# Reordering the VectorE and ScalarE work around the gate chunks, and swapping the PSUM banks of keys, values and queries, in a two-layer encoder step

**Profiler page.** One profiled execution on the slowest core, in us unless ns is written; L12 is line 12 of the kernel. 1 busy time (PEld: TensorE's weight loads), 2 busy tenths in 40 slices (PEclk: granted clock), 3 DMA queues, 4 the chain that ended last, 5 costly groups with the idle time before them and its releaser, 6 DMA issues.

```text
span 1528.2 us, 23055 instructions
## 1 busy us (share of the span) xinstructions
PE 1464.2 (96%) x7942; PEld 1284.1 (84%) x7942; DVE 1211.9 (79%) x1448; ACT 1007.7 (66%) x1271; POOL 34.9 (2%) x62
## 2 busy tenths in 40 slices
PE   6999999997979899999999999999999999999985
PEld 5999999997968788888888888888888888888774
DVE  6645455457784689989999999999989999998886
ACT  5423333355674677877877877787787777787772
POOL 2000000000000000000000000000000000000000
PEclk9999999998999999999999999999999999999998
DMA  9343344434321699999999999999999999999921
GB/s 345 139 166 137 143 160 142 161 136 169 125 91 56 223 377 385 358 398 385 353 401 381 374 389 378 372 389 378 373 385 381 387 378 374 379 372 397 374 109 35
DMA packets 66819, 437.59 MB, mean 286 GB/s; under 512 B 8483, under 2 KB 12195, under 8 KB 15696
## 3 DMA queue, kind: packets, MB, share of 16 engines
q1 hardware_dynamic: 63584, 426.77, 72.4%
q0 software_dynamic: 2768, 9.89, 2.5%
q10 hardware_dynamic: 416, 0.26, 0.1%
HBM read 428.11 MB, written 8.77 MB: 286 GB/s over the span
## 4 chain that ended last, share of the span: by engine, by line
PE 88%; DVE 5%; ACT 2%; issue 1%; DVEq 0%; POOL 0%; ACTq 0%
PE PS L688 85%; PE PS L1018 2%; DVE s_Sl L1091 1%; DVE s_rstd L1100 1%; PE PS L983 0%; DVE s_G L1255 0%; ACT s_G L528 0%; DVE s_G L1258 0%; ACT s_Sh L419 0%; PE PS L908 0%; DVE s_Al L1104 0%; DVE s_xT L1259 0%; DVE s_hT L1125 0%; DVE s_st L1314 0%; PE PS L1043 0%
## 5 line engine op out<-in xcount | busy, mean ns | idle before, releaser
L1091 DVE TENSOR_TENSOR s_Sl<-s_raw,s_Sh 128x1024 fp32r<-128x1024 f32 x798 | 938.9, 1221 | 139.2 <-ACT s_Sh L419 136.4
L419 ACT ACTIVATE s_Sh<-s_raw 128x1024 fp32r<-128x1024 f32 x798 | 800.0, 1053 | 224.0 <-PE PS L688 223.2
L688 PE MATMUL PS<-s_Sh,s_Ah 128*128 128x512 f32 x1344 | 529.5, 394 | 1.2 <-DVE s_Al L1096 1.2
L688 PE MATMUL PS<-s_Sh,s_Al 128*128 128x512 f32 x1344 | 523.8, 390 | 0.0
L688 PE MATMUL PS<-s_Sl,s_Ah 128*128 128x512 f32 x1344 | 523.2, 389 | 0.0
L688 PE MATMUL PS<-s_Ah,s_Sh 128*128 128x320 f32 x1008 | 318.9, 316 | 19.6 <-DVE s_G L1255 9.3
L688 PE MATMUL PS<-s_Al,s_Sh 128*128 128x320 f32 x1008 | 315.5, 313 | 0.0
L688 PE MATMUL PS<-s_Ah,s_Sl 128*128 128x320 f32 x1008 | 315.4, 313 | 0.0
L688 PEld LDWEIGHTS PS<-s_Sh,s_Al 128*128 128x128 f32 x1344 | 252.2, 188 | 53.1
L688 PEld LDWEIGHTS PS<-s_Sh,s_Ah 128*128 128x128 f32 x1344 | 252.4, 188 | 52.1 <-issue 1.4
L688 PEld LDWEIGHTS PS<-s_Sl,s_Ah 128*128 128x128 f32 x1344 | 252.6, 188 | 50.5
(11 more groups left out here) (189 smaller groups left out, 582.2 us busy)
## 6 DMA issues: line engine op xcount, KB each, us to landing
s_raw<-in_w_moe SPq DMA_DIRECT2D x336, 1024.0 KB, 6.2
s_raw<-in_w_trunk SPq DMA_DIRECT2D x63, 1024.0 KB, 4.8
y_dram<-s_G POOLq DMA_DIRECT2D x3, 512.0 KB, 4.0
s_xT<-in_xT SPq DMA_DIRECT2D x2, 640.0 KB, 11.9
out_yT<-s_hT SPq DMA_DIRECT2D x4, 320.0 KB, 2.4
s_G<-in_x_rows SPq DMA_DIRECT2D x2, 512.0 KB, 5.7
rows_dram<-s_G SPq DMA_DIRECT2D x2, 512.0 KB, 2.8
s_G<-y_dram SPq DMA_DIRECT2D x2, 512.0 KB, 8.5
```

Of the source, the lines that this page charges most:

```text
L419: nc.scalar.activation(Sh[:, q % NSPL, o:o + UNIT // 2], raw[:, q % NRAW, o:o + UNIT // 2], ACT.Copy).then_inc(hi_ready, 1)
L688: return nc.tensor.matmul(out, w, m, start=start, stop=stop, **kw)
L1091: last = nc.vector.tensor_tensor(Sl[:, q % NSPL, o:o + UNIT // 2], raw[:, q % NRAW, o:o + UNIT // 2], Sh[:, q % NSPL, o:o + UNIT // 2].bit ...
```

**Starting point.**

- time, median of 3 runs: 1527.67 us (1527.2 to 1529.04)
- the profiled execution: 1529.96 us; span 1528.2 us
- PE (matmul) busy: 1464.2 us, 96%
- DVE (VectorE) busy: 1211.9 us, 79%
- ACT (ScalarE) busy: 1007.7 us, 66%
- chain that ended last, by engine: PE 88%, DVE 5%, ACT 2%, issue 1%

**Computes.**

```python
for i in range(DEPTH):
    h = _rmsnorm(x, g_mix[i])
    if i < N_A:
        x = x + _pool_mixer(h, pool_prev[i], pool_mask, w_pool[i], pool_scale[i])
    else:
        q = (h @ w_q[j] + b_q[j]).reshape(b, t, N_KV_HEADS, GROUP, HEAD_DIM)
        o = _swa_prompt(q, kk, vv, sinks[j])          # or _swa_sample
        x = x + o @ w_o[j]
    h = _rmsnorm(x, g_ffn[i])
    x = x + (_swiglu(h, ...) if i % 2 == 0 else _moe(h, ...))
    e_ple = p[i] @ w_ple_proj[i]
    gate = jax.nn.sigmoid(_rmsnorm(x, g_ple[i]) @ w_ple_gate[i])
    x = x + gate * e_ple
    if i == N_A - 1:
        kv_in = _rmsnorm(x, g_kv)
        k = kv_in @ w_k + b_k
        v = kv_in @ w_v + b_v
return _rmsnorm(x, g_final), ...
```

**Change tried.** In both gate phases VectorE scales chunk c before it multiplies and adds chunk c - 1, so that the sigmoid of one chunk runs beside the work on its neighbour; the splits that stood between (`lo(q + 4)` ahead of the loop, the next two units inside it) and the table loads are put at other places in the lists. Keys and values go to banks 0 to 3 and queries to banks 4 to 7 (before: the other way round, partly), so TensorE waits for four scaled gate chunks instead of eight ahead of the key and value product. The masks are written after the transposed values are copied. In attention the split of unit Q_O + 2 moves behind the loop, and `probabilities(0)` moves ahead of `query_scaled(3)`. At the start of the dense SwiGLU one norm matmul and one split move ahead. After the last expert one split moves behind the scatter's additions, and half of the scatter waits for half of its operand.

```diff
-QBANK = (0, 2, 6, 4)
+QBANK = (4, 6, 4, 6)
-STATB = {1: 7, 2: 7, 3: 2, 4: 7, 5: 7, 6: 7}
+STATB = {1: 7, 2: 7, 3: 7, 4: 7, 5: 7, 6: 7}
@@ -471,13 +471,15 @@
                 o = GUOFF[d]
                 nc.scalar.activation(view(Ah, o, 2 * T), src, ACT.Copy).then_inc(gh_ready, 1)
 
-            def six_units(i):
-                for j in range(6):
+            def six_units(i, j0=0):
+                for j in range(j0, 6):
                     if j % 2 == 0:
                         silu(i, j // 2)
                     hi(Q_UP + j + NSPL, i)
 
-            six_units(0)
+            hi(Q_UP + NSPL)
+            silu(0, 0)
+            six_units(0, 1)
             with act.Fori(1, 4) as i:
                 six_units(i)
             silu(0, 12)
@@ -514,33 +516,33 @@
                     high_g(s, g, k, c, c + 1)
                     if not layer:
                         embedding(0, q, c)
-                table(ACT.Sqrt)
                 if ahead:
                     hi(q + 2, r)
                 squares(k, 0, KC)
+                table(ACT.Sqrt)
                 if ahead:
                     hi(q + 3, r)
                 hi(q + 4, r)
                 root(k)
-                for u in range(4):
-                    for c in (2 * u, 2 * u + 1):
-                        act.wait_ge(gsc_ready, KC * layer + c + 1)
-                        nc.scalar.activation(sig[:, c % 2, :], sig[:, c % 2, :], ACT.Sigmoid).then_inc(sig_ready, 1)
-                    if u == 3:
-                        table(ACT.Sqrt)
-                    if layer and u:
-                        squares(k + 1, 2 * u - 2, 2 * u)
-                    if ahead and u in (1, 2):
-                        high_g(3, G_KV, 3, 2 * u - 2, min(2 * u, 3))
-                        hi(q + 4 + u, r)
+                for c in range(KC):
+                    act.wait_ge(gsc_ready, KC * layer + c + 1)
+                    nc.scalar.activation(sig[:, c % 2, :], sig[:, c % 2, :], ACT.Sigmoid).then_inc(sig_ready, 1)
+                    if ahead and c in (3, 5):
+                        hi(q + 5 + (c - 3) // 2, r)
+                    if ahead and c >= 5:
+                        high_g(3, G_KV, 3, c - 5, c - 4)
+                    if layer and c >= 2:
+                        squares(k + 1, c - 2, c - 1)
                 if layer:
                     squares(k + 1, KC - 2, KC)
+                    table(ACT.Sqrt)
                     root(k + 1)
 
             gate_phase(0, 2, 2, G_PLE0, Q_PROJ, 0, True)
             act.wait_ge(unit_done, Q_PROJ + 5)
             high_g(3, G_KV, 3, 3, KC)
             squares(3, 0, KC)
+            table(ACT.Sqrt)
             hi(Q_GATE + 6)
             for c in range(KC):
                 if c == KC - 1:
@@ -569,7 +571,8 @@
                 act.wait_ge(qs_ready, u + 1)
                 for c in (2 * u, 2 * u + 1):
                     nc.scalar.activation(qT[:, c, :], hT[:, 4 + 2 * (u % 2) + c % 2, :], ACT.Identity, bias=vec[:, B_Q, c:c + 1]).then_inc(q_ready, 1)
-                hi(Q_Q + u + 3)
+                if u < 3:
+                    hi(Q_Q + u + 3)
 
             def exps(j):
 
@@ -607,6 +610,7 @@
                 if j:
                     high_o(j - 1)
             high_o(KC - 1)
+            hi(Q_O + 2)
             table(ACT.Sqrt)
             hi(Q_O + 3)
             for u in range(4):
@@ -765,6 +769,8 @@
 
                 w = [tuple(unit(q + n, KC)) for n in range(len(banks))]
                 for k in range(KC):
+                    if s == 1 and k == KC - 1:
+                        norm(1)
                     pe.wait_ge(hl_ready, KC * s + k + 1)
                     for (wh, wl), bank in zip(w, banks):
                         for f in range(2):
@@ -776,7 +782,6 @@
 
             pe.wait_ge(x_ready, 4)
             chunk_by_chunk(Q_UP, (0, 2), 1)
-            norm(1)
             for j in range(2, 6):
                 up_unit(j)
             with pe.Fori(1, 4) as i:
@@ -836,13 +841,15 @@
                             pe.wait_ge(std_ready, k + 1)
                         pe.wait_ge(eple_ready, KC * layer + order.index(c) + 1)
                         dense(PS[:, c, 0:T], wh, wl, f, Ah3, Al3, (hl_ready, KC * s)).then_inc(unit_done if f else half_done, 1)
-                pe.wait_ge(gsc_ready, KC * (layer + 1))
                 if layer:
+                    pe.wait_ge(gsc_ready, KC * 2)
                     norm(k + 1)
 
             gate_phase(0, 2, 2, Q_PROJ, 0)
 
-            chunk_by_chunk(Q_K, (4, 6), 3, kv_left)
+            pe.wait_ge(gsc_ready, 4)
+            chunk_by_chunk(Q_K, (0, 2), 3, kv_left)
+            pe.wait_ge(gsc_ready, KC)
             norm(3)
 
             def scores(j):
@@ -883,8 +890,8 @@
                     pe.wait_ge(v_ready, 3)
                 if u == 1:
                     pe.wait_ge(std_ready, 4)
-                if u == 2:
-                    pe.wait_ge(kvs_ready, 2)
+                if u >= 2:
+                    pe.wait_ge(qs_ready, u - 1)
                 wh, wl = unit(Q_Q + u, KC)
                 for f in range(2):
                     dense(PS[:, QBANK[u] + f, 0:T], wh, wl, f, Ah3, Al3, (hl_ready, 4 * KC)).then_inc(unit_done if f else half_done, 1)
@@ -895,12 +902,14 @@
                         n = TS if t == 2 else P
                         for a in range(2):
                             o = 256 * (t % 2) + P * a
-                            last = nc.tensor.transpose(PS[0:n, 4 + t // 2, o:o + P], vT[:, a, P * t:P * t + n], ident[:, :])
+                            last = nc.tensor.transpose(PS[0:n, t // 2, o:o + P], vT[:, a, P * t:P * t + n], ident[:, :])
                     last.then_inc(vt_done, 1)
             def transposed(j):
                 for n in range(2):
 
                     pe.wait_ge(p_ready, 2 * j + n + 1)
+                    if j == 0:
+                        pe.wait_ge(qs_ready, n + 3)
                     if j:
                         pe.wait_ge(pT_ready, 2 * j + n - 1)
                     for blk in range(4):
@@ -1065,9 +1074,11 @@
             turn(lambda k: m * (NE * k) + (NE - 1) * k, True)
             end = m * (NE * RND) + (NE - 1) * RND
             pe.wait_ge(PT_ready, 1)
-            pe.wait_ge(yl_ready, 2)
+            pe.wait_ge(yl_ready, 1)
             pe.wait_ge(y_added, KC)
             for c in range(KC):
+                if c == KC // 2:
+                    pe.wait_ge(yl_ready, 2)
                 o = slice(P * c, P * c + P)
                 mm(PS[:, c, 0:T], ysh[:, o], PT[:, :], True, False)
                 mm(PS[:, c, 0:T], ysl[:, o], PT[:, :], False, True).then_inc(scat_done, 1)
@@ -1194,15 +1205,17 @@
                 v.wait_ge(unit_done, r * 6 + (Q_UP + 2 * b + 1))
                 nc.vector.tensor_tensor(gmt, PS[:, bank:bank + 2, 0:T], rstd2, ALU.mult).then_inc(gm_ready, 1)
 
-            def six_units(i, at):
-                for j in range(6):
+            def six_units(i, at, j0=0):
+                for j in range(j0, 6):
                     if j % 2:
                         glu_dense(i, j // 2, at(j // 2))
                     else:
                         gate_scaled(i, j // 2)
                     lo(Q_UP + j + NSPL, i)
 
-            six_units(0, lambda b: view(G, 2 * T * b, 2 * T, 2))
+            lo(Q_UP + NSPL)
+            gate_scaled(0, 0)
+            six_units(0, j0=1, at=lambda b: view(G, 2 * T * b, 2 * T, 2))
             with v.Fori(1, 4) as i:
                 six_units(i, lambda b: G[:, bass.ds(i * (6 * T) + 2 * T * b, 2 * T)].rearrange("p (k n) -> p k n", k=2))
 
@@ -1246,26 +1259,27 @@
                 if ahead:
                     lo(q + 3, r)
                 norm(k)
-                lo(q + 4, r)
-                for c in range(KC):
-                    if c % 2:
-                        v.wait_ge(unit_done, r * NRAW + (q + 2 + c // 2))
-                    else:
-                        v.wait_ge(half_done, 12 * layer + c // 2 + 1)
-                    nc.vector.tensor_tensor(sig[:, c % 2, :], PS[:, c, 0:T], rstd[:, :], ALU.mult).then_inc(gsc_ready, 1)
-                    v.wait_ge(eple_ready, KC * layer + ORDS[layer].index(c) + 1)
-                    v.wait_ge(sig_ready, KC * layer + c + 1)
-                    link(nc.vector.tensor_tensor(gtm[:, c % 2, :], sig[:, c % 2, :], ep3s[layer][:, c, :], ALU.mult))
-                    nc.vector.tensor_tensor(xT[:, c, :], xT[:, c, :], gtm[:, c % 2, :], ALU.add).then_inc(x_ready, 1)
-                    if ahead:
-                        if 4 <= c <= 6:
-                            low_g(3, G_KV, c - 4)
-                        if c in (4, 5):
-                            lo(q + 1 + c, r)
-                    elif c % 2 and c > 1:
-                        for d in (c - 3, c - 2):
-                            if d:
-                                added(k + 1, d)
+                for c in range(KC + 1):
+                    if c < KC:
+                        if c % 2:
+                            v.wait_ge(unit_done, r * NRAW + (q + 2 + c // 2))
```

(45 more changed lines are left out.)

**Estimate beforehand.** Most of the span was taken as TensorE's own dense and expert work, unchanged in length; its waits for VectorE could be won. Terms 7.5 + 3 + 5.5 + 3.5 + 2 + 2 = 23.5 us, less 2 allowed, gave 1506 us, range 1500 to 1513.

**Outcome.** The kernel now needs 1.6% less time.

The changed kernel took 1502.93 us (median of 4 runs, 1501.17 to 1505.93) against 1528.36 us for the kernel before it (4 runs, 1527.2 to 1530.05): 25.4 us less, a ratio of 0.9835 with a 95% interval of 0.9815 to 0.9855. The span of its profiled execution is 1502.2 us (before 1528.2).

A forecast was written before the change was run, and what follows sets the result against it.

The forecast's parts named there:

- new small waits: Anywhere in the changed kernel: an allowance of 2 us taken off the summed gain of 23.5 us.
- First gate phase: Ahead of keys and values: pipelined chunks and only four scaled chunks needed bring back 7.5 us of TensorE's wait.
- The clock behind the idle time: The 146 matmuls after the first gate phase: about 147 ns each instead of 168, another 3 us.
- Attention: Ahead of the first probabilities: the 2.36 us split leaves the path and TensorE's wait of 6.1 shrinks by 5.5 us.
- Later masks: Query stage: later masks, with the split order, could make scores wait; part of the way to a slower kernel, no separate size.
- Last gate phase: At the last norm: only three or four chunk steps remain after TensorE's chunks, so the 8.4 us wait shrinks by about 3.5.
- Early dense wait: Early in the dense layer: of TensorE's 2.1 us wait for VectorE, 2 us are won.
- Split behind the last expert: Behind the last expert: gain bounded by the split's 2.36 us, taken as 2 us.
- The way to the other side: Query-stage scores wait and the transfer-paced expert stream gives back the earlier start: about 1530 us; chance of slower 0.02.

**Why the prediction was right, and which steps of it missed.**

The main cause of the 25.4 us by which the kernel became faster (1528.4 to 1502.9 us) is VectorE's order of work in the two gate phases. Before, it scaled a chunk, waited for ScalarE's sigmoid, multiplied and added, 2.03 us a chunk, and so finished behind TensorE in both phases. Pipelined, with the scaling of the next chunk put into the wait, it needs about 1.4 us a chunk. With the chunks put back in sequence and all else as changed, the kernel took 1515.0 us, 12.1 more than with the full change, 11.5 of them in the gate phases and the matmuls behind the first; with the pipelining alone put into the kernel before, it took 1517.8 against 1529.0, 11.2 less, 9.4 of them there. The second part is attention: with one weight split and the last query scaling put back ahead of the first probabilities, the kernel took 1509.8 us, 6.9 more, 5.9 of them in the attention stretch. Two smaller moves, at the start of the dense layer and behind the last expert, gave 2.4 and 2.0 us. Together that is 20 to 22 of the 26.4 us between the traces; the rest lies with the other moves in the gate phases and with a clock that came out differently from one execution to the next, which no run separates.

Point by point:

- **The forecast of 1506 us with 1500 to 1513 held, 3 us too careful.** Its terms added to 23.5 us, from which 2 were taken off for new small waits. No such waits of that size came: ahead of the queries TensorE stands 0.6 us where it had stood 0.15, and in the whole attention stretch 5.9 us were still won where 5.5 were forecast. About 1.7 us of the gain were in no term of the sum and are not shown to be the change's work (the final norm's matmul and the piece ahead of the expert stream, below).
- **First gate phase, 7.5 us forecast.** From the root of the gate phase's norm to the first key and value matmul the traces show 26.81 us before and 18.91 after: 7.9 us. The size held, one reason for it did not. The prediction had TensorE released "with only four scaled chunks needed". With TensorE made to wait for all eight again the kernel took 1502.57 us, the same as the full change, and the wait grew from 1.4 to 1.7 us. By the time that the first low chunk is there, the eighth scaling is nearly done; the swap of the banks frees nothing that anyone waits for at this place. Of the 7.9 us, pipelining alone gave 5.9, and with the chunks in sequence again 6.4 were lost; what is left came with the other moves in the list (the split of the last gate unit from ahead of the loop into it, and what stood between the last chunks), which no run separated.
- **The clock behind the idle time, 3 us forecast.** The 146 matmuls of keys, values and the first queries took 24.58 us at a mean granted clock of 0.88 before and 21.89 us at 1.00 after, 2.7 us. But this gain did not come with a part of the wait: with pipelining alone the wait was still 3.3 us, the clock behind it 0.89, and the matmuls took 24.4 us in the one execution traced, so nearly nothing of it came. The granted clock is a share of full speed, and 0.50 is the lower of its two levels: in the kernel before, the first 5.9 us of these matmuls ran at 0.50, with pipelining alone the first 5.5, and with the full change none. The Trainium skill, "TensorE: Matmul & The Clock Gate", Part 1, has the array's clock at 1.2 or 2.4 GHz by how busy it has been of late; the trace agrees, with a mean granted clock of 0.77 within the wait of 9.3 us and of 1.00 across the wait of 1.4 us.
- **Attention, 5.5 us forecast, all of it as waiting.** One split of 2.36 us on VectorE, and ScalarE's half ahead of it, stood between the first scores and the first probabilities although its unit was needed only after attention. Off that path, TensorE's longest wait in the stage fell from 6.1 to 1.3 us and the stage shortened by 5.9 us. Only 4.2 of these are time that TensorE stood idle. The other 1.7 came from its matmuls there, 48.95 us at a mean granted clock of 0.94 before and 47.25 at 1.00 after, which the forecast had not counted. That the total came out near was in part luck: the waiting won was less than forecast, and what the clock gave was left out. With the split and the query scaling put back, the wait of 6.1 us and the 0.94 returned; which of the two gave how much was not separated. Later masks, the risk that the prediction named, cost nothing that shows.
- **Last gate phase, 3.5 us forecast; the wait shrank by 3.9 and the stretch by 4.4.** VectorE's lateness behind TensorE's last gate matmul fell from 3.3 us to 0.02; from there to the final norm's matmul it took 5.1 us before and 4.5 after, where ScalarE's load of the table for the root no longer stands ahead of the last squares. With pipelining alone, which leaves that load where it was, the wait was 5.2 us instead of 4.5. The final norm's matmuls themselves took 0.90 instead of 1.42 us, but the shorter wait does not account for this half microsecond: behind the same wait of 4.5 us they took 1.04 us where TensorE was made to wait for all eight chunks in the first gate phase, and 1.42 us in the three runs that put back attention, the dense start or the last split. The granted clock across them was 0.80, 0.69 and three times 0.50; why it fell earlier in some executions stays open. The Trainium skill, "ScalarE: Activation LUTs", section "What ACT_TABLE_LOAD costs", has 1283 ns for the load and a drain of about 1380 ns with it; the trace agrees on the load, 1.28 us, and shows no such drain here: in the kernel before, the load began within 0.02 us of the end of the sigmoid ahead of it, and ScalarE's next instruction within 0.02 us of the end of the load.
- **Early dense wait, 2 us forecast, 2.4 measured.** With the norm matmul and the split put back alone, the stretch from the first dense matmul to the next root returned from 317.0 to 319.4 us.
- **Split behind the last expert, 2 us forecast, 2.0 measured.** With that split alone ahead of the scatter's additions again (and the scatter waiting for its whole operand), the stretch from the last expert to the root of the last gate phase returned from 18.55 to 20.56 us.
- **Not forecast: 1.2 us between the output projection and the expert stream,** where no line was changed. The gain lies in one piece, 33 matmuls that took 7.45 us at a mean granted clock of 0.59 before and 6.30 us at 0.73 after, behind the same wait of 2.7 us. The other runs tie it to no move: with pipelining alone the piece took 7.37 us, and with the chunks in sequence again 6.24. Where attention or the start of the dense layer alone was put back it took 4.8 us at 1.00, but then TensorE waited 1.6 us for a DMA, the next 72 matmuls took 18.2 us instead of 16.6, and up to the end of the last expert it was 1011.4 us as in the kernel before, against 1010.3 with the full change. Why the clock was granted differently stays open.
- **The way to the other side,** that the expert stream would give back an earlier start, did not happen: it took 953.57 us before and 953.59 after. TensorE is busy for 953.49 us of it in the trace of before, so here it waits for no transfer, and the stream moves as a block.

**What to carry to other kernels.**

Where one engine does the first and third step of a chain and another the second, let the first engine start the next item ahead of its third step; here that took 2.03 us a chunk to 1.4 and was worth 9 to 12 us of the 25. A weight split or a table load that is needed late should not stand early in an engine's list: look at what the chain of waits passes through and ask of each piece when its result is needed. Price such moves stage by stage, by the distance between the same two events in both traces: the stages add up to the total, and variation at the start of the run cancels out. Read the granted clock beside each stage: a stage can change its length by a microsecond although nothing in it was changed.

**What the runs showed of the hardware that was not expected.**

The clock loss is not in proportion to the wait ahead of it: the same 146 matmuls took 24.58 us behind a wait of 9.3, 23.29 behind 6.8, 24.39 behind 3.3 and 21.89 behind 1.4, in one traced execution each. It goes with the time that the matmuls ran at the lower granted clock of 0.50: 5.9, 3.1, 5.5 and 0 us, and 2.7, 1.4, 2.5 and 0 us lost, somewhat under half of that time. The last microseconds of a wait can therefore be worth more than the first: from 9.3 to 3.3 saved the 6 us of waiting and 0.2 of clock, and from 3.3 to 1.4 saved 1.9 of waiting and 2.5 of clock.

Nor does the same wait always bring the same clock. Behind a wait of 4.5 us ahead of the final norm, the granted clock was still at 1.00 through the wait in two executions, and the two matmuls took 0.90 and 1.04 us; in three others the clock fell within the wait (means of 0.73 to 0.88), and the two matmuls took 1.42 us at 0.50. Half a microsecond in such a place is not evidence for a change.

The first matmul of the dense layer began between 29.1 and 32.0 us in the eight traces of this study, with the same work ahead of it. That is a spread of 2.9 us, as large as several of the terms measured, and it shifts the whole rest of the run.
